# An eight-core trunk kernel: squares moved between the gelus of v, a statistic moved behind the pool channels, final scaling spread anew, first layer reordered

### What does this kernel compute?

```python
def trunk_layer(x, c, ...):
    mod = jax.nn.silu(c) @ w_ada + b_ada
    sh1, sc1, g1, sh2, sc2, g2 = jnp.split(mod, N_MOD, axis=-1)
    h = rms_norm(x, norm_mix_g) * (1.0 + sc1[:, None]) + sh1[:, None]
    z = h @ w_in                                   # 1024 -> [a 512 | u 512 | v 512]
    a = z[..., :POOL_WIDTH]
    u = gelu(z[..., POOL_WIDTH:POOL_WIDTH + SGU_WIDTH])
    v = layer_norm(gelu(z[..., POOL_WIDTH + SGU_WIDTH:]), v_norm_g, v_norm_b)
    ya, new_prev = pool_mixer(a, prev_pool, pos0, w_pool, pool_scale)   # windows 2/4/8/16
    yb = spatial_gating(u, v, w_spatial, b_spatial)                     # chunks of 128 positions
    x = x + g1[:, None] * (jnp.concatenate([ya, yb], axis=-1) @ w_out)
    h2 = rms_norm(x, norm_ffn_g) * (1.0 + sc2[:, None]) + sh2[:, None]
    f = jnp.square(jax.nn.relu(h2 @ w_ff1)) @ w_ff2
    x = x + g2[:, None] * f
    return x, new_prev, v
```

### Which lines change?

- First layer of a later tile: on ACT, a square of B follows each gelu of v of A, and the other four squares follow them; on DVE, the sum of B's squares comes right behind the statistics of v, ahead of the layer norm and the pooling, and `xn` of B is mixed with the pooling of A; on TensorE, the statistic of B stands behind the a groups.
- The final scaling of P: four behind the statistics of v of B, four behind `halo_out`, in place of two behind each pooling.
- The root of v of B stands ahead of the copies of a, in every layer.
- The squares of A at the end of a layer are taken in the order in which the MLP writes x, mixed with `h_write` of the next tile, and their sum is taken in steps.
- First tile, first layer: A's whole input projection is ahead of B's and C's statistics; the parameters have a semaphore of their own, so DVE no longer waits for the bias rows at the start; the mask product and three constant loads come later.

```diff
--- before.py
+++ after.py
@@ -225,6 +225,7 @@
             return tallies[-1]
 
 
+        t_par = tally("par_in", 16)
         t_small = tally("small_in", 16)
         t_const = tally("const_in", 16)
         t_cast = [tally("cast%d_in" % j, 16) for j in range(RING)]
@@ -469,18 +470,20 @@
                 v_groups(A, t, l)
                 if t and l == 0:
                     stat(sub_b(t - 1), ("nf", 2 * t - 1, 0))
-                else:
+                elif l:
                     stat(B, ("n1", B.q, l))
-                if C:
-                    stat(C, ("n1", C.q, l))
+                    if C:
+                        stat(C, ("n1", C.q, l))
                 au_groups(A, t, l, "a", 0, t_a, t_ae)
-                au_groups(A, t, l, "u", 1, t_u, t_ug, range(2))
                 if t and l == 0:
                     stat(B, ("n1", B.q, l))
-                au_groups(A, t, l, "u", 1, t_u, t_ug, range(2, 4))
+                au_groups(A, t, l, "u", 1, t_u, t_ug)
                 if first:
                     mods("in", 0)
-                if t and l == 0:
+                    stat(B, ("n1", B.q, l))
+                    stat(C, ("n1", C.q, l))
+                    bias_sums()
+                if l == 0:
                     spatial(A, l)
                     ya(A, l)
                     v_groups(B, t, l)
@@ -488,8 +491,6 @@
                 else:
                     v_groups(B, t, l)
                     spatial(A, l)
-                    if first:
-                        bias_sums()
                     au_groups(B, t, l, "a", 0, t_a, t_ae)
                     ya(A, l)
                 au_groups(B, t, l, "u", 1, t_u, t_ug)
@@ -610,9 +611,9 @@
                                bias=mod[:, l, 24 * w + k, S.b:S.b + 1], scale=gm[:, l, w, k, S.b:S.b + 1]
                                ).then_inc(t_h.up(key + (k,)), 1)
 
-            def v_gelu(S, l):
+            def v_gelu(S, l, cs=range(4)):
                 cn = min(128, S.n)
-                for c in range(S.n // cn):
+                for c in cs if S.i < 2 else (0,):
                     if v := t_v.due(E, ("v", S.q, l, c)):
                         act.wait_ge(t_v.sem, v)
                     if S.i == 1 and (v := t_nt.due(E, (S.q - 1, l, c))):
@@ -683,8 +684,8 @@
             of_x = lambda S: lambda k: (x_in(S.q, k // 2), S.q)
             of_o = lambda S, l: lambda k: (t_xo, ("o", S.q, l, k))
             of_f = lambda S, l: lambda k: (t_xf, ("f2", S.q, l, 1, k))
-            if v := t_small.due(E, "smallp"):
-                act.wait_ge(t_small.sem, v)
+            if v := t_par.due(E, "smallp"):
+                act.wait_ge(t_par.sem, v)
             tables(SILUS)
             act.activation(out=scb[:, :, :], in_=smallp[:, C_C:C_C + 24].rearrange("p (k b) -> p k b", b=3),
                            func=AF.Silu).then_inc(t_scb.up("scb"), 1)
@@ -701,23 +702,39 @@
                 if t and l == 0:
                     P = sub_b(t - 1)
                     squares(P, ("nf", P.q, 0), of_f(P, 1))
-                    v_gelu(A, l)
+                    for c in range(4):
+                        v_gelu(A, l, (c,))
+                        squares(B, nB, of_x(B), (c,))
+                    squares(B, nB, of_x(B), range(4, 8))
                     v_root(A, l)
                     root(P, ("nf", P.q, 0))
                     a_copy(A, l)
-                    squares(B, nB, of_x(B), range(0, 4))
-                    u_gelu(A, l, 0)
-                    u_gelu(A, l, 1)
-                    squares(B, nB, of_x(B), range(4, 8))
                     root(B, nB)
                     for k in range(KD):
                         h_write(B, nB, k)
-                        if k < 2:
-                            u_gelu(A, l, k + 2)
+                        if k % 2:
+                            u_gelu(A, l, k // 2)
+                elif t == 0 and l == 0:
+                    v_gelu(A, l)
+                    keep(("in", l, 0, 2))
+                    v_root(A, l)
+                    a_copy(A, l)
+                    keep(("in", l, 0, 0))
+                    for m in range(4):
+                        u_gelu(A, l, m)
+                    keep(("in", l, 0, 1))
+                    squares(B, nB, of_x(B))
+                    squares(C, nC, of_x(C))
+                    root(B, nB)
+                    root(C, nC)
+                    for k in range(KD):
+                        h_write(B, nB, k)
+                    for k in range(KD):
+                        h_write(C, nC, k)
                 else:
-                    squares(B, nB, of_f(B, l - 1) if l else of_x(B))
+                    squares(B, nB, of_f(B, l - 1))
                     if C:
-                        squares(C, nC, of_x(C) if l == 0 else of_f(C, l - 1))
+                        squares(C, nC, of_f(C, l - 1))
                     v_gelu(A, l)
                     if t == 0:
                         keep(("in", l, 0, 2))
@@ -738,12 +755,12 @@
                         u_gelu(A, l, m)
                     if t == 0:
                         keep(("in", l, 0, 1))
-                if t and l == 0:
+                if l == 0:
                     ya_scale(A, l)
                 v_gelu(B, l)
+                v_root(B, l)
                 a_copy(B, l)
-                v_root(B, l)
-                if not (t and l == 0):
+                if l:
                     ya_scale(A, l)
                 for m in range(4):
                     u_gelu(B, l, m)
@@ -805,10 +822,12 @@
                     S = sub_a(t + 1)
                     squares(S, ("n1", S.q, 0), of_x(S))
                     root(S, ("n1", S.q, 0))
-                    for k in range(KD):
-                        h_write(S, ("n1", S.q, 0), k)
                 key = norms_after(t, l)
-                squares(A, key, of_f(A, l))
+                for r in range(4):
+                    if l == DEPTH - 1 and t + 1 < NT:
+                        h_write(S, ("n1", S.q, 0), 2 * r)
+                        h_write(S, ("n1", S.q, 0), 2 * r + 1)
+                    squares(A, key, of_f(A, l), (r, r + 4))
                 root(A, key)
                 if l + 1 < DEPTH:
                     for k in range(KD):
@@ -837,22 +856,24 @@
 
 
             def sumsq(S, key, steps=range(4)):
+
                 src = sqc if S.i == 2 else sq
                 n = S.n
+                pairs = ((0, 2), (4,), (6,)) if key[0] == "n2" else ((0, 4), (2,), (3,))
+                pair = lambda k: src[:, k:k + 2, :n] if key[0] == "n2" or k in (0, 4) else src[:, k:k + 5:4, :n]
                 for step in steps:
-                    for k in ((0, 1, 2, 3), (4, 5), (6, 7), ())[step]:
+                    for k in ((0, 1, 2, 3), (4, 5), (6, 7), ())[step] if key[0] == "n2" else ((0, 1, 4, 5), (2, 6), (3, 7), ())[step]:
                         if v := t_sq.due(E, key + (k,)):
                             dve.wait_ge(t_sq.sem, v)
                     if step == 0:
                         if acc_key[0] and (v := t_ss.due(E, acc_key[0])):
                             dve.wait_ge(t_ss.sem, v)
                         acc_key[0] = key
-                        ins = dve.tensor_tensor(out=acc[:, :, :n], in0=src[:, 0:2, :n], in1=src[:, 2:4, :n], op=ALU.add)
+                        ins = dve.tensor_tensor(out=acc[:, :, :n], in0=pair(pairs[0][0]), in1=pair(pairs[0][1]), op=ALU.add)
                     elif step < 3:
                         if v := t_acc.due(E, key + (step - 1,)):
                             dve.wait_ge(t_acc.sem, v)
-                        ins = dve.tensor_tensor(out=acc[:, :, :n], in0=acc[:, :, :n],
-                                                in1=src[:, 2 * step + 2:2 * step + 4, :n], op=ALU.add)
+                        ins = dve.tensor_tensor(out=acc[:, :, :n], in0=acc[:, :, :n], in1=pair(pairs[step][0]), op=ALU.add)
                     else:
                         if v := t_acc.due(E, key + (2,)):
                             dve.wait_ge(t_acc.sem, v)
@@ -1069,8 +1090,8 @@
             def mod_add(l, j, hb):
                 if v := t_mod.due(E, ("mod", l, j, hb)):
                     dve.wait_ge(t_mod.sem, v)
-                if v := t_small.due(E, "smallp"):
-                    dve.wait_ge(t_small.sem, v)
+                if v := t_par.due(E, "smallp"):
+                    dve.wait_ge(t_par.sem, v)
                 c, n = C_BADA + l * 48 + j * 8 + hb * 4, j * 8 + hb * 4
                 dve.tensor_tensor(out=mod[:, l, n:n + 4, :],
                                   in0=ps[banks.of[("mod", l, j, hb)]][:, 0:12].rearrange("p (j b) -> p j b", b=3),
@@ -1091,14 +1112,16 @@
             dve.memset(ones[:, :], 1.0).then_inc(t_set.up("ones"), 1)
             dve.memset(a_sub[:, :, 0:16], 0.0).then_inc(t_set.up("zero"), 1)
             dve.memset(a_c[:, :, 0:16], 0.0).then_inc(t_set.up("zeroc"), 1)
-            if v := t_small.due(E, "bs1"):
-                dve.wait_ge(t_small.sem, v)
+            if v := t_par.due(E, "smallp"):
+                dve.wait_ge(t_par.sem, v)
```

(57 more changed lines are left out.)

### Where does the old version spend its time?

The page is one execution under the profiler, slowest core; times in us unless marked ns, Lnnn a source line. Parts: engine busy times, 40 slices in busy tenths (PEclk is TensorE's granted clock), DMA queues, the critical chain, the costliest instruction groups (busy, mean ns, idle before and its releaser), DMA issues.

```text
span 5237.0 us, 71353 instructions; the slowest of 8 cores (5221.2 to 5237.0 us)
## 1 busy us (share of the span) xinstructions
PE 4892.1 (93%) x24317; PEld 2236.1 (43%) x24317; DVE 2384.3 (46%) x3858; ACT 1850.4 (35%) x3082; POOL 231.1 (4%) x309
## 2 busy tenths in 40 slices
PE   4798998999989999899999999899998999989998
PEld 2344444444434444344444444444443444434443
DVE  3423635435353444635345263453635445463543
ACT  3313414335242433514234152432514334252422
POOL 0000000000010000100001000000001000000000
PEclk9899999999999999999999999999999999999999
DMA  6697463222132222221223122222213212222221
GB/s 144 135 192 153 128 157 138 93 73 73 65 137 73 73 73 106 88 81 70 78 95 105 65 73 81 98 104 73 73 73 121 81 65 81 80 98 82 72 81 57
DMA packets 79117, 496.01 MB, mean 95 GB/s; under 512 B 9264, under 2 KB 10032, under 8 KB 27312
## 3 DMA queue, kind: packets, MB, share of 16 engines
q1 hardware_dynamic: 45824, 316.42, 17.1%
q0 software_dynamic: 26896, 130.99, 11.1%
q10 hardware_dynamic: 6048, 44.04, 2.1%
HBM read 482.87 MB, written 78.32 MB: 107 GB/s over the span
## 4 chain that ended last, share of the span: by engine, by line
PE 82%; DVE 5%; DMA 4%; ACT 4%; issue 3%; POOL 1%; another core or an unknown queue 0%; DVEq 0%; ACTq 0%; SPq 0%; POOLq 0%
PE ps L431 33%; PE ps L444 32%; PE ps L380 7%; PE ps L418 5%; PE ps L370 4%; ACT h L609 2%; DMA ring<-w_ff 1%; DVE wsum L991 1%; ACT sq L583 1%; DMA xs<-bsrow 1%; DMA wb<-ring 1%; DVE tfs L1019 1%; ACT L569 1%; DVE acc L854 1%; DVE tfn L880 1%
## 5 line engine op out<-in xcount | busy, mean ns | idle before, releaser
L431 PE MATMUL ps<-h,ring 128*128 128x512 bf16 (+1 forms) x8704 | 1801.2, 369 | 19.5 <-ACT h L609 10.6
L444 PE MATMUL ps<-Z,ring 128*128 128x512 bf16 (+1 forms) x8704 | 1803.3, 370 | 13.3 <-DMA ring<-w_ff 13.3
L672 ACT ACTIVATE tfr<-ps 128x512 f32<-128x512 f32 (+1 forms) x1088 | 617.8, 574 | 1925.2 <-PE ps L431 1892.0
L431 PEld LDWEIGHTS ps<-h,ring 128*128 128x128 bf16 x8704 | 818.6, 98 | 994.0 <-issue 37.4
L444 PEld LDWEIGHTS ps<-Z,ring 128*128 128x128 bf16 x8704 | 819.4, 98 | 985.4 <-issue 28.4
L1051 DVE TENSOR_TENSOR Z<-tfr 128x512 bf16<-128x512 f32 (+1 forms) x1088 | 715.6, 664 | 959.4 <-ACT tfr L672 957.8
L1066 DVE SCALAR_TENSOR_TENSOR xs<-ps,mod,xs 128x512 f32<-128x512 f32 (+1 forms) x544 | 392.1, 723 | 1198.7 <-PE ps L444 1196.3
L583 ACT ACTIVATE sq<-xs 128x512 bf16<-128x512 f32 x640 | 368.3, 621 | 731.2 <-DVE xs L1066 398.9
L418 PE MATMUL ps<-Z,ring 128*128 128x512 bf16 (+1 forms) x2176 | 494.7, 389 | 25.2 <-DVE tfs L1019 13.5
L380 PE MATMUL ps<-h,ring 128*128 128x512 bf16 (+1 forms) x2176 | 469.2, 376 | 3.6 <-DVE tfs L1019 1.9
L609 ACT ACTIVATE h<-tfn,mod,gm 128x512 bf16<-128x512 f32 (+1 forms) x544 | 402.0, 782 | 150.8 <-DVE tfn L880 150.7
(11 more groups left out here) (86 smaller groups left out, 1232.0 us busy)
## 6 DMA issues: line engine op xcount, KB each, us to landing
ring<-wb SPq DMA_DIRECT2D x294, 1024.0 KB, 4.9
wb<-ring ACTq DMA_DIRECT2D x42, 1024.0 KB, 9.7
ring<-w_ff POOLq DMA_DIRECT2D x32, 1024.0 KB, 15.9
y_d<-xs POOLq DMA_DIRECT2D x64, 512.0 KB, 3.7
xs<-x_d POOLq DMA_DIRECT2D x52, 512.0 KB, 7.8
ring<-w_ada POOLq DMA_DIRECT2D x24, 1024.0 KB, 23.5
xs<-x_d SPq DMA_DIRECT2D x12, 512.0 KB, 21.0
ring<-w_in POOLq DMA_DIRECT2D x6, 1024.0 KB, 38.0
```

What stands on the lines that cost most here:

```text
L431: ins = pe.matmul(p[:, :S.n], w[:, qd, i, k, :], h[:, k, S.s0:S.s0 + S.n], start=k == 0, stop=k == KD - 1)
L444: ins = pe.matmul(p[:, :S.n], w[:, i, c, :], hid[:, c, S.s0:S.s0 + S.n], start=c == 0, stop=c == 15)
L672: act.activation(out=tfr[j][:, :S.n], in_=ps[banks.of[key]][:, :S.n], func=AF.Relu).then_inc(t_relu.up(key), 1)
```

### What were the times without the change?

| | us |
|---|---|
| median of 3 runs | 5261.43 |
| lowest, highest | 5257.37, 5810.78 |
| the profiled execution: its own time | 5238.52 |
| its span (slowest core, core 6) | 5237.0 |
| spans of the 8 cores | 5221.2 to 5237.0 |
| PE busy | 4892.1 (93%) |
| DVE busy | 2384.3 (46%) |
| ACT busy | 1850.4 (35%) |
| POOL busy | 231.1 (4%) |
| granted clock, mean of core 6 | 0.971 |

### Faster or slower?

The kernel now needs 2.3% less time.

The changed kernel took 5140.28 us, median of four runs (the fastest 5131.47), against 5261.43 before. The ratio is 0.9768, with a 95% interval of 0.9740 to 0.9796: 2.3% faster, and by that ratio 122 us. The profiled execution took 5143.26 us, its slowest core 5141.5 us.

The account below looks back on a forecast made before the run. TensorE was taken to bound the kernel (93% busy), so only its idle time could be won: 14.1 us in each of seven tiles, 99 us, and 6 us at the start; 5261 less 105 gave 5156 us, range 5120 to 5205.

Parts of the forecast that it names:

- the first premise: Whole kernel: TensorE bounds it at 93% busy, so only its idle time can be won.
- A's half, forecast 8 us a tile: First layer of a later tile: v of B starts at about 2121 us, not 2129.1, so 8 us won.
- B's half, forecast 4.4 us a tile: Around B's last pooling matmul: final scaling moves into DVE's idle time, leaving 2.5 us idle, 4.4 us won.
- End of the layer, forecast 1.7 us a tile: The wait of 2.00 us for A's last norm should shrink by 1.7 us.
- The first tile, forecast 6 us won: At the start: v of B begins 3 us sooner, w_out lands 8 us sooner, later cast loads leave 6 us.

Follow-up runs that it names:

- A's half: Later first layers only: B's statistic behind the a groups, its sum ahead of the layer norm, products mixed with A's pooling, against the kernel before; ratio 0.9899.
- B's half: Only P's final scaling moved out of the pooling loop and the root of v of B ahead of the a copies, against the kernel before; ratio 0.9916.

### Why the prediction failed in three of its terms, though its sum came near

The change made the kernel 2.3% faster (ratio 0.9768, interval 0.9740 to 0.9796; when run again 0.9729, 0.9694 to 0.9765). I had forecast 5156 us, 105 us less, with a chance of a half for more than 2%; it took 5140 us, 122 us less by the ratio. That the two lie near each other is in part luck, as errors of opposite sign met in the sum. The later tiles won 136 us where 99 were forecast. The step that failed there was the first premise, that only TensorE's idle time can be won: TensorE's busy time fell too, by 6.0 us a tile. The first tile was forecast to win 6 us, and its second layer came 4 to 7 us later.

**The main cause: in the first layer of the seven later tiles DVE and ACT now do B's statistic and P's scaling where TensorE does not wait for them.** The sum for the last norm, taken in steps at the end of a layer, adds some 4 us a tile. A later tile takes 605.1 us in place of 624.5 (means over the cores), 19.5 us less, 136 us in seven tiles, more than the whole gain. Of the 19.5 us, 13.5 are idle time of TensorE and 6.0 are the same matmuls at a higher granted clock: over six of the tiles a core spent 157 us at half clock before and 51 us after. With each part put alone into the kernel before, A's half gave a ratio of 0.9899, B's half 0.9916, the end of the layer 0.9955 and the first tile 1.0005; the four add up to 2.25%, against 2.3% and 2.7% in the two comparisons of the whole. In the length of a tile the three parts give 8.1, 6.2 and 4.2 us alone, 18.5 together, against 19.5 for the whole.

**A's half, forecast 8 us a tile: right.** The reasoning was that the sum of B's squares stood on DVE behind A's whole pooling, that moved ahead it would be done before TensorE needed it, and that the gates, behind eight products and the poolings, would let v of B start 8 us sooner. From v of A to v of B it now takes 29.05 us in place of 36.83. With this part alone it was 29.05 too, and the stretches behind it did not grow (284.58 against 285.20 and 302.76 against 302.49), so B's half takes nothing back. The remaining wait was somewhat less than forecast: 6.5 us in A's pooling matmuls were expected, and 4.26 us there and 0.69 us before v of B were seen.

**B's half, forecast 4.4 us a tile: the mechanism was right, the term too small.** I had taken the waits around B's last pooling matmul, 6.95 us with final scaling between the poolings, against 2.5 us in the second layer without it. The waits did fall so, to 2.54 us in the tile shown. But the stretch from v of B to the second layer fell by 6.6 us with this part alone (285.20 to 278.63), and to 277.35 us with the whole change. The step that failed was to count only the idle time. With this part alone the mean idle time of the stretch fell by 4.96 us and the busy time of the same matmuls by 1.62 us. This view of the stretches (us, engine busy and instructions for PE, PEld, DVE, ACT and POOL, then PEclk, DMA share, GB/s) shows where, for the kernel before, first around B's last pooling matmul and then behind it:

```profile
2165.00:2174.00 9.00, 2.34 (x5) 0.55 (x6) 6.55 (x10) 4.36 (x8) 6.17 (x9) 0.61 0.69 217
2174.00:2183.00 9.00, 9.00 (x35) 3.72 (x34) 4.07 (x7) 1.27 (x3) 1.55 (x2) 0.82 0.20 80
```

and for the changed kernel at the same place of the same tile:

```profile
2155.00:2162.00 7.00, 4.46 (x21) 1.81 (x20) 6.79 (x10) 4.42 (x8) 3.47 (x4) 1.00 0.04 15
2162.00:2170.00 8.00, 8.00 (x38) 3.64 (x39) 4.53 (x7) 1.74 (x3) 1.76 (x2) 1.00 0.01 5
```

Before, TensorE had waited for most of the first 9 us, the granted clock there was 0.61 of full speed, and in the next 9 us, with TensorE busy all the time, still 0.82, so part of them was at the 1.2 GHz level. After, it is 1.00 in both. The 32 matmuls behind the last wait took 8.74 us before and 7.07 us after. Not every tile is like this one: of 56 (eight cores, seven tiles) the granted clock behind the last wait was 1.00 in none before, in 32 with B's half alone and in 46 with the whole change, so 2.5 us of waiting at this place can still be followed by a lower clock. The Trainium skill, page "TensorE: Matmul & The Clock Gate", Part 1, describes a gate that halves this clock after idleness and gives it back with activity; this trace agrees, with 0.61 around the longer waits and 1.00 around the shorter ones.

**End of the layer, forecast 1.7 us a tile: too small for the same reason.** The wait of 2.00 us for the sum of the last norm vanished, and in the tile shown the 96 matmuls behind it took 20.88 us in place of 22.57. The stretch of the second layer fell by 3.4 us with this part alone, 2.05 us of it idle time and 1.40 us busy time. Only in 22 of 56 places had the clock been lower behind this wait, so the mean lies between the two costs.

**The first tile, forecast 6 us won: wrong.** I expected that v of B would start 3 us sooner and run on with fewer pauses, so that w_out would land 8 us sooner. It was later: with this part alone v of B started at 110.8 us (median of the cores) in place of 104.7, and the second layer at 501.9 in place of 494.9. The step that failed was to let B's statistic stand behind A's whole projection at no cost, as if the weights were there. In the changed kernel TensorE waits 6.64 and 3.07 us for w_in and 4.31 us for w_ada ahead of that statistic, which comes at 95.6 us in place of 84.3; on DVE its sum stands behind the modulation that needs this w_ada. Behind it the gates of A wait for sixteen products, of B and C, and for the bias rows (a pooling matmul waits 7.59 us for their bank), and v of B now waits for the gates. The earlier start of v of A, at 48.0 in place of 56.4 us, wins nothing. In the time of the whole this is small: ratio 1.0005, interval 0.9974 to 1.0037. With the first tile's order put back in the changed kernel the second layer started at 494.3 us again. How the 7 us divide between the late statistic, the bias rows and the products of C was not tried.

**Why 136 us became 122 us.** The first tile took back 4 to 7 us (its second layer started at 501.3 us, when run again at 499.3, in place of 494.9). What is left hangs on late cores, two of one die that start the second tile some 20 us behind the others, and executions with such cores are on both sides. In the profiled execution of the changed kernel two cores started the second tile at 867.5 and 881.3 us, where the other six did between 829 and 857, and one of the two was the slowest core of the chip. The kernel before has executions that look the same: its times lie in two groups, in one comparison four at 5238 to 5243 us and seven at 5257 to 5267 us, the slowest core of one die being 16 to 25 us behind the slowest of the other in the longer ones. The two profiled executions in which no core was late took 5238.5 us before and 5112.1 us after, 126 us less, near the 136 less these. So the 142 us of the second ratio (0.9729) owe part of their size to the mixture: four of its six times of the kernel before are of the longer group and two of its three times of the changed kernel are not. The intervals of the two comparisons overlap.

### What carries over to other kernels?

When a tensor engine waits, price the wait with what follows it: compare the same group of matmuls with and without the wait ahead of it (here 8.74 against 7.07 us for 32 matmuls, 22.57 against 20.88 for 96), look at the granted clock of that stretch, and do it over all tiles and cores, as the same wait of 2 us was followed by a lower clock in some places and not in others. When a statistic is moved behind more matmuls, ask whether their weights have landed: in the later tiles they had, and the move won 8 us a tile; in the first tile they had not, and it lost 7 us. Off-path work that only needs a gap, like the final scaling here, belongs where its engine waits anyhow, not in a loop whose every step frees a bank; with it moved (and a root taken earlier) a tile was 6.2 us shorter.

### What did the runs show of the hardware that I had not expected?

In the second layer of the first tile some cores ran for about 150 us at a granted clock of 0.81, with TensorE busy throughout. Two cores of the changed kernel in the same stretch, core 5 and then core 6 of the same die:

```profile
620.00:740.00 120.00, 120.00 (x630) 53.41 (x629) 39.97 (x79) 29.93 (x65) 3.17 (x6) 0.81 0.53 133
```

```profile
620.00:740.00 120.00, 119.32 (x793) 59.01 (x805) 40.63 (x81) 24.73 (x60) 4.75 (x9) 1.00 0.64 150
```

In 120 us core 5 started 630 matmuls and core 6 793. It struck cores 4 and 5 in this execution, 0 and 1 with the first layer put back, 6 and 7 with only the first layer changed, and none when the changed kernel was run again. So it is tied to none of the parts; each time it was two cores of one die. Executions of the kernel before with one die some 20 us longer may be the same thing, but none of them has a trace. Before the stretch at 0.81, core 5 had waited 2.34, 1.64 and 5.16 us within 16 us, and its mean granted clock from 600 to 620 us was 0.76; but core 0, at 0.78 in the same 20 us, was at 1.00 from 620 to 740 us. What sets it off stays open. The Trainium skill, in the same page and part, tells of a current limit that holds a whole die at 13/16 of the clock, which is 0.8125. The level agrees with the 0.81 here; the extent does not, as core 6 of the same die was at 1.00 in the same stretch.
